# Two-layer encoder trunk on eight cores: the transposes of the normalised rows

## The diff under test

The eight TensorE transposes of a tile and VectorE's copy of them are gone, and with them the PSUM buffers `pT`. The SP engine issues eight transposing transfers for each tile instead, each of one 128x128 bf16 block from `xn` straight into `hT`. Each is issued after the tile's normalisation, behind the loads of x for the tile four further on. The groups of a key block wait until all transfers of their four tiles have landed, and VectorE writes a buffer `xn` again when the eight transfers that read it have landed. The matmul groups then run in plain order.

```diff
@@ -139,11 +139,11 @@
         d_xt = evs("d_xt", NX)
         d_ost = evs("d_ost", 4)
         e_sq, e_sqrt, e_rstd = ev("e_sq"), ev("e_sqrt"), ev("e_rstd")
-        e_xn, e_tr, e_hT = ev("e_xn"), ev("e_tr"), ev("e_hT")
+        e_xn = ev("e_xn")
         e_acc, e_evac, e_uz = ev("e_acc"), ev("e_evac"), ev("e_uz")
-        e_bn, e_ba = ev("e_bn"), ev("e_ba")
+        e_bn, e_ba, d_hT = ev("e_bn"), ev("e_ba"), evs("d_hT", 4)
         PROJ = [d_gpre, d_bgt, *d_wb, *d_xt, *d_ost,
-                e_sq, e_sqrt, e_rstd, e_xn, e_tr, e_hT, e_acc, e_evac, e_uz, e_bn, e_ba]
+                e_sq, e_sqrt, e_rstd, e_xn, *d_hT, e_acc, e_evac, e_uz, e_bn, e_ba]
 
 
         d_ln = evs("d_ln", 2)
@@ -237,7 +237,6 @@
                 xt = [sb(st, f"xt{i}", [128, D], F32) for i in range(NX)]
                 xn = [sb(st, f"xn{i}", [128, D], BF16) for i in range(4)]
                 junk = sb(st, "junk0", [128, D], F32)
-                pT = [ps(st, f"pT{i}", [128, 8, 128], BF16) for i in range(4)]
                 ssall = sb(st, "ssall", [128, nTW], F32)
                 rstdall = sb(st, "rstdall", [128, nTW], F32)
 
@@ -297,7 +296,9 @@
                 for s in range(4):
                     d_ost[s].count = len(range(s, n_ost, 4))
                 e_sq.count = e_sqrt.count = e_rstd.count = nTW
-                e_xn.count = e_tr.count = e_hT.count = nTW
+                e_xn.count = nTW
+                for s in range(4):
+                    d_hT[s].count = 8 * len(range(s, nTW, 4))
                 e_acc.count = e_evac.count = NG
                 e_uz.count = n_za
                 e_bn.count, e_ba.count = 4 * nTF, nTF
@@ -311,8 +312,17 @@
                     SP.e.dma_start(out=bgt[:], in_=bgt_d[l]).then_inc(*d_bgt.tick())
                     for j in range(4):
                         load_x(j)
-                    for j in range(4, nTW):
-                        load_x(j)
+                    def turn(j):
+
+                        SP.wait_ge(e_xn, j)
+                        for kc in range(8):
+                            SP.e.dma_start_transpose(out=hT[:, kc, j * 128:(j + 1) * 128],
+                                                     in_=xn[j % 4][:, kc * 128:(kc + 1) * 128]).then_inc(*d_hT[j % 4].tick())
+
+                    for j in range(4, nTW + 4):
+                        if j < nTW:
+                            load_x(j)
+                        turn(j - 4)
 
                     n_q = max(ost_of[g] for g in range(NG) if groups[g][1] == "q")
                     for n in range(n_q - 3, n_q + 1):
@@ -326,20 +336,13 @@
                             "(p r) e -> p r e", r=16)).then_inc(*d_vF.tick())
 
                 def pe_proj():
-                    def transposes(j):
-                        PE.wait_ge(e_xn, j)
-                        PE.wait_ge(e_hT, j - 4)
-                        for kc in range(8):
-                            t = PE.e.transpose(out=pT[j % 4][:, kc, :], in_=xn[j % 4][:, kc * 128:(kc + 1) * 128],
-                                               identity=ident[:])
-                        t.then_inc(*e_tr.tick())
-
                     def group(g):
                         b, kind, c, t = groups[g]
                         PE.wait_ge(d_wb[b % 3], b // 3)
                         PE.wait_ge(e_evac, g - 4)
                         if kind == "k":
-                            PE.wait_ge(e_hT, 4 * t + 3)
+                            for i in range(4):
+                                PE.wait_ge(d_hT[i], 8 * t + 7)
                         w, p = wb[b % 3], acc[g % 4]
                         for kc in range(8):
                             if kind in ("v", "gv"):
@@ -352,17 +355,7 @@
                         m.then_inc(*e_acc.tick())
 
                     PE.wait_ge(e_const, 3)
-                    for j in range(4):
-                        transposes(j)
-                    for tb in range(nBW):
-                        for c in range(4):
-                            group(tb * 8 + c)
-                        if tb + 1 < nBW:
-                            for j in range(tb * 4 + 4, tb * 4 + 8):
-                                transposes(j)
-                        for c in range(4):
-                            group(tb * 8 + 4 + c)
-                    for g in range(8 * nBW, NG):
+                    for g in range(NG):
                         group(g)
 
                 def act_proj():
@@ -417,23 +410,13 @@
                         DVE.wait_ge(e_rstd, j)
                         DVE.wait_ge(d_gpre, 0)
                         DVE.wait_ge(d_xt[j % NX], j // NX)
-                        DVE.wait_ge(e_tr, j - 4)
+
+                        DVE.wait_ge(d_hT[j % 4], 8 * (j // 4) - 1)
                         DVE.e.scalar_tensor_tensor(out=xn[j % 4][:], in0=xt[j % NX][:], scalar=rstdall[:, j:j + 1],
                                                    in1=gpre_bc[:], op0=ALU.mult, op1=ALU.mult).then_inc(*e_xn.tick())
 
-                    def copy_h(j):
-                        DVE.wait_ge(e_tr, j)
-                        DVE.e.tensor_copy(out=hT[:, :, j * 128:(j + 1) * 128], in_=pT[j % 4][:]).then_inc(*e_hT.tick())
-
-                    for j in range(4):
+                    for j in range(nTW):
                         norm(j)
-                    for j in range(4):
-                        copy_h(j)
-                    for tb in range(nBW - 1):
-                        for j in range(tb * 4 + 4, tb * 4 + 8):
-                            norm(j)
-                        for j in range(tb * 4 + 4, tb * 4 + 8):
-                            copy_h(j)
                     nz = 0
                     for b in range(2, NBLK):
                         if groups[first_g[b]][1] == "gv":
@@ -508,7 +491,7 @@
                 pool_proj()
                 proj_end = marks(PROJ)
 
-                banks_end = marks([e_evac, e_hT])
+                banks_end = marks([e_evac])
                 for x in PROJ:
                     x.close()
 
```

## The computation

```python
def hybrid_layer(x, ...):
    h = rms_norm(x, g_pre)              # x * rsqrt(mean(x^2) + eps) * g_pre
    proj = h @ w_in
    u_a, v_a, z_a, q_b, k_b, v_b, z_b, gate_a, gate_b = jnp.split(proj, SPLIT_OFFS, axis=-1)
    y_a = spatial_gating(gelu(u_a), gelu(v_a), ln_g, ln_b, w_s, b_s) * silu(z_a)
    y_b = mixture_of_dilations(q_b, k_b, v_b).reshape(B, S, 1024) * silu(z_b)
    m = sigmoid(gate_a + b_gate[:1024]) * (y_a @ w_pa) + sigmoid(gate_b + b_gate[1024:]) * (y_b @ w_pb)
    return x + rms_norm(m @ w_o, g_post)
```

## Where the time went without the edit

| | |
|---|---|
| time, median of 3 runs | 3326.2 us (3307.81 to 3330.77) |
| the profiled execution, its own time | 3313.03 us |
| span of its slowest core | 3311.7 us (the eight: 3287.1 to 3311.7) |
| mean granted TensorE clock of that core | 0.963 of full speed |
| PE busy | 2919.4 us (88%) |
| DVE busy | 1022.9 us (31%) |
| ACT busy | 1140.8 us (34%) |
| POOL busy | 1020.9 us (31%) |
| DMA | 415.05 MB in 315817 packets, mean 125 GB/s |
| queue of the SP transfers (q1) | 196720 packets, 193.08 MB, 19.7% of 16 engines |
| queue of the GpSimd transfers (q0) | 118848 packets, 218.86 MB, 26.9% |
| chain that ended last, by engine | PE 71%, DMA 9%, issue 6%, DVE 5%, ACT 4%, SP queue 2%, POOL 2% |

### One profiled run, no edit

How to read it: one execution, slowest core, us unless ns; L and a number is a source line. 1 busy time by engine, 2 the same in 40 slices (tenths; PEclk the granted TensorE clock), 3 DMA queues, 4 the chain that set the end, 5 groups by cost and what they waited for, 6 DMA issues and landing times.

```text
span 3311.7 us, 48274 instructions; the slowest of 8 cores (3287.1 to 3311.7 us)
## 1 busy us (share of the span) xinstructions
PE 2919.4 (88%) x15171; PEld 1429.6 (43%) x15470; DVE 1022.9 (31%) x1984; ACT 1140.8 (34%) x2071; POOL 1020.9 (31%) x1426
## 2 busy tenths in 40 slices
PE   5989899999999878885889949999999997885897
PEld 2434344444444445552444424444444444552443
DVE  3400000033111256665455324000032114674442
ACT  3523333333333356660000115333333334660001
POOL 1233233332111201114565522333332111114564
PEclk9999999999999999997999979999999998996999
DMA  7434533333221266627455255446443317748343
GB/s 189 149 90 105 139 102 102 102 102 88 64 64 52 70 153 165 163 67 220 137 171 198 102 149 176 108 103 146 115 114 88 75 53 161 200 119 230 120 154 105
DMA packets 315817, 415.05 MB, mean 125 GB/s; under 512 B 142998, under 2 KB 245582, under 8 KB 314288
## 3 DMA queue, kind: packets, MB, share of 16 engines
q0 software_dynamic: 118848, 218.86, 26.9%
q1 hardware_dynamic: 196720, 193.08, 19.7%
HBM read 340.78 MB, written 144.85 MB: 147 GB/s over the span
## 4 chain that ended last, share of the span: by engine, by line
PE 71%; DMA 9%; issue 6%; DVE 5%; ACT 4%; SPq 2%; POOL 2%; DVEq 0%; ACTq 0%; POOLq 0%
PE ps_acc L350 35%; PE ps_acc L346 12%; PE ps_pap L1153 7%; PE ps_rp L1165 4%; PE ps_pbp L1145 3%; PE ps_ops L805 2%; DMA sb_wb<-w_in 2%; ACT sb_pre L835 2%; PE ps_stp L756 2%; PE ps_den L809 1%; DVE sb_pre L876 1%; ACT sb_junk L373 1%; DMA v<-sb_ost 1%; POOL sb_pre L1277 1%; SPq L1069 1%
## 5 line engine op out<-in xcount | busy, mean ns | idle before, releaser
L350 PE MATMUL ps_acc<-sb_hT,sb_wb 128*128 128x512 bf16 x5889 | 1306.3, 381 | 43.4 <-ACT sb_ost L411 23.7
L350 PEld LDWEIGHTS ps_acc<-sb_hT,sb_wb 128*128 128x128 bf16 x6016 | 590.3, 98 | 753.6 <-issue 55.7
L411 ACT ACTIVATE sb_ost<-ps_acc 128x512 bf16<-128x512 f32 x544 | 318.9, 597 | 661.3 <-PE ps_acc L346 252.2
L346 PE MATMUL ps_acc<-sb_wb,sb_hT 128*128 128x512 bf16 x2132 | 471.9, 381 | 17.1 <-ACT sb_ost L411 14.6
L443 DVE BATCH_NORM_STATS2 sb_lnst<-sb_ost 128x6 f32<-128x512 bf16 x160 | 108.8, 692 | 995.8 <-ACT sb_ost L411 995.8
L835 ACT ACTIVATE sb_pre<-ps_stp 128x512 bf16<-128x512 f32 (+3 forms) x568 | 305.4, 550 | 222.7 <-PE ps_stp L758 87.3
L346 PEld LDWEIGHTS ps_acc<-sb_wb,sb_hT 128*128 128x128 bf16 x2176 | 213.2, 98 | 275.2 <-issue 21.7
L1153 PE MATMUL ps_pap<-sb_pre,sb_wpa 128*128 128x512 bf16 x1251 | 289.6, 381 | 17.8 <-POOL sb_pre L1277 16.2
L1193 ACT ACTIVATE sb_pre<-ps_rp 128x512 bf16<-128x512 f32 x80 | 47.8, 597 | 612.8 <-PE ps_rp L1165 612.8
L456 DVE TENSOR_TENSOR sb_ost<-sb_zt,sb_ust 128x512 bf16<-128x512 bf16 x160 | 67.9, 425 | 478.8 <-ACT sb_zt L397 463.2
L809 PE MATMUL ps_den<-sb_pre,sb_sel 128*128 128x128 bf16 (+5 forms) x1048 | 204.0, 272 | 3.8 <-ACT sb_oF L849 2.1
(11 more groups left out here) (104 smaller groups left out, 2829.0 us busy)
## 6 DMA issues: line engine op xcount, KB each, us to landing
sb_wb<-w_in POOLq DMA_DIRECT2D x48, 1024.0 KB, 9.8
gT<-sb_ost POOLq DMA_DIRECT2D x160, 128.0 KB, 2.0
gv<-sb_ost POOLq DMA_DIRECT2D x160, 128.0 KB, 2.1
uzT<-sb_ost POOLq DMA_DIRECT2D x160, 128.0 KB, 2.0
sb_gvt<-gv SPq DMA_DIRECT2D x40, 512.0 KB, 7.4
sb_pre<-uzT SPq DMA_DIRECT2D x20, 1024.0 KB, 13.4
sb_gtt<-gT SPq DMA_DIRECT2D x80, 256.0 KB, 3.7
sb_xt<-x SPq DMA_DIRECT2D x32, 512.0 KB, 7.1
```

The source lines that it names most:

```text
L346: m = PE.e.matmul(p[:], lhsT=hT[:, kc, t * 128:(t + 1) * 128], rhs=w[:, kc, :], start=(kc == 0), stop=(kc == 7))
L350: m = PE.e.matmul(p[:], lhsT=w[:, kc, cc * 128:(cc + 1) * 128], rhs=hT[:, kc, t * 512:(t + 1) * 512], start=(kc == 0), stop=(kc == 7))
L411: ACT.e.activation(out=o[:], in_=p[:], func=f).then_inc(*e_evac.tick())
```

## Timing with the edit

The kernel now needs 10.9% more time.

The changed kernel takes 3673.13 us (median of 5 runs) where the kernel before takes 3326.2 us: slower by about 347 us. Its profiled execution has a span of 3671.8 us on the slowest core, 360.1 us more than before. Some executions of every kernel here had the cores of one die at a lower granted clock and are some per cent longer; all ratios, and every time that is told of a single execution, are of the others, and by them the changed kernel takes 1.1086 of the time before (95% interval 1.1037 to 1.1135), some 360 us more.

A forecast was written before the change was run, and what follows sets the result against it. It took TensorE to bound the kernel where the change acts, with SP's issue at 0.63 us falling behind it: 26 us late in layer one and 20 us in layer two, +46 us, 3372 us, range 3290 to 3560 us.

The forecast's parts named there:

- The direction: Whole kernel: slower, by 46 us; chances were slower by over 1% 0.54, within 1% 0.27, faster by over 1% 0.19.
- the bound: Key stages: SP's issue of 256 transposing transfers in layer one and 192 in layer two would make TensorE wait.
- the price of one transposing issue: On SP: estimated at 0.63 us, one and a half times a plain transfer's 0.42 us; twice the price gave +140 us.
- the forecast's own formula: Layer one's last tile turned at 15 + 161 + 13 = 189 us, against TensorE's last key block at about 163 us.
- The factor of 1.75: Both key stages: layer one 26 us late, layer two, with three quarters of the tiles, 20 us.
- at a plain transfer's price: On SP: 0.42 us an issue, all done by 136 us, ahead of TensorE; the 37 us come in full, 3289 us.
- The gain of at most 37 us: Key blocks on TensorE: 7 + 5 blocks times 3.1 us saved, 1.1%, the first block's transposes being off the path.
- the 3.1 us a block: TensorE's key block of 17.1 us: transposes of 1.55 and 0.61 us and some 1 us waiting for the last normalised tile.

## Looking back

### Why the prediction was wrong

The forecast was 3372 us, slower by 46 us, in a range of 3290 to 3560 us; the kernel took 3673 us. The direction and the bound held, and the term that decided it, the price of one transposing issue, was mis-sized by a factor of two.

- **What bounds the stage.** It named SP's issue as the new bound of the key stage. That was right: the changed kernel's chain of waits spends 551 us on the one line that issues transposing transfers, and TensorE idled 457 us waiting for them. SP's issue of eight transposing instructions for each tile is the main cause of the 347 us.
- **The price of one issue, the step that failed.** No trace of the kernel before held a transposing transfer, and the forecast took one and a half times a plain one's 0.42 us, 0.63 us. The trace after shows 1.233 us in the median and 1.28 us from one to the next, twice that. The plain price was itself read from a small transfer of a bias table: with all eight blocks of a tile sent as plain transfers, each issue took 0.586 us and the kernel 3438 us. So transposing costs 2.1 times a plain one, and the plain price itself is 40% above the one taken.
- **The sum.** With 1.28 us in the forecast's own formula, layer one is done at 15 + 256 x 1.28 + 32 x 0.58 = 361 us (measured: 366.5 us, landing included) where TensorE began its last block at 163 us. 198 us times 1.75 for the two layers is 347 us, and 347 us were measured; that it agrees to the microsecond is chance, as the two profiled executions are 360 us apart. The factor of 1.75 was right: the two key stages lost 206 and 157 us.
- **A wait that the forecast put at nothing.** It held that at a plain transfer's price all tiles would be issued by 136 us, ahead of TensorE, and the kernel would take 3289 us. With plain transfers, which follow each other every 0.61 to 0.63 us, the price that was taken, it took 3438 us, some 125 us more than before and not 46 us. The forecast's own formula, at the 5.6 us that a tile cost SP there, gives 15 + 32 x 5.6 = 194 us, 31 us late, and 54 us for both layers. Of the rest, 43.7 us are waits of SP between tiles for one that is not yet normalised, because ScalarE squares it only behind key groups of the block before; the formula lets SP issue without a pause. The last 27 us or so were not taken apart. In the changed kernel this wait is hidden behind the slower issues, so it is no part of the 347 us.
- **The range.** Its upper end of 3560 us allows for about 1.05 us an issue, as 15 + 256 x 1.05 + 13 is 134 us late, times 1.75. A price that no row shows wanted a wider range on that side.
- **The gain of at most 37 us.** It was to come in full if SP kept ahead. It didn't come: with one transfer of 128x1024 a tile, which makes SP's issue cheap, the kernel took 3333 us and not 3289 us, as each block's last tile was normalised late and then landed some 7.6 us after its issue, and TensorE still waited. With the sums of squares a block earlier as well, it took 3301 us, and the kernel before, with TensorE's transposes and only that edit, took 3294 us. Of the 3.1 us a block, half was the wait for the normalised tile, which needs no transfers to go: in that last kernel a block comes every 15.6 us, against 17.1 us before and 14.0 us of matmuls. The transposes themselves cost 1.6 us a block, 19 us in all, and without them that goes into a later first matmul, 39.4 instead of 31.9 us in layer one, and into 5.13 us of waiting in an early block.
- **Not in the forecast.** TensorE's granted clock fell to 0.68 over the key stage, where it stood idle between blocks, and a block's matmuls took 15.7 to 16.9 us instead of 14.0. While SP sets the pace that hides behind the next wait; only the last block of each layer pays it, some 2 us each by these rows.

What the 1.28 us belong to is shown by four kernels that move the same rows: sixteen transfers of 64x128 a tile (1.228 us an issue, 4223 us), eight of 128x128 (1.233 us, 3673 us), one of 128x1024 (1.232 us at the least, 1.37 us in the median, 3333 us), and four transposing in alternation with four plain (1.240 us, 3544 us). It goes in the main by the instruction and hardly by the data: sixteen times the data raised the median from 1.23 to 1.37 us and the shortest from 1.09 to 1.23 us. A plain transfer of a block just ahead does not shorten it. One limit shows: of the issues of 128x1024, 23 of 56 took over 1.5 us, up to 9.75 us, and the mean was 2.25 us, against 9.9 us for eight issues of 1.24 us. The DMA engines agree that they were not the bound: the SP transfers' queue took 19.8% of 3671.8 us against 19.7% of 3311.7 us, 75 us more of all 16 engines, or 0.17 us for each of 448 transfers.

The Trainium skill, page "DMA: Bandwidth & Descriptors", section "Rules for kernel authors", says of many small transfers to coalesce them into one large one, since under 64 KB one pays mostly overhead. The runs agree: blocks of 32 KB issued in 1.23 us and a whole tile of 256 KB in 1.37 us, each in the median. The same page, in the section "Why a DMA increments its semaphore by 16 and not by 1", gives for what it calls previous generations 631 cycles of instruction time for a small transposing transfer from HBM and 512 for a plain one, and for 8,192 tiles transposed between SBUF and SBUF 262,144 cycles, with one push command for each tile. The ratio of the first two is 1.23, and by it the forecast would have been lower still; measured here, between SBUF and SBUF, are 1.24 us and 0.588 us, a ratio of 2.1. An issue time that grows in step with the amount turned is not seen either: from 64x128 to 128x1024 the shortest issue went from 1.09 to 1.23 us. The measurement decides.

### What to carry to other kernels

When transfers replace work of a busy engine, count their instructions first: issues per block times the price of one, against that block's time on the engine that sets the pace. Here 32 x 1.28 = 41 us stood against 14 us, and one instruction that covers the whole tile brought back 340 us. Then look at the latency: a transfer that lands 5 to 8 us after its issue must be started a stage earlier than the work that it replaces, and the first one of a stage can't be. Ask too what the new engine itself waits for between its instructions. And give the price of an instruction that no row shows a wide range: here 1.28 us stood against the 0.42 us of the one row that there was, three times as much.

### What was not expected of the hardware

The loads of x are the same instructions in both kernels, and yet take longer to issue among other transfers. The line of the loads in the kernel before, and in the one after, in ns:

```profile
...
L308 SPq DMA_DIRECT2D sb_xt<-x x32: 327/328/1449, 2.4 to 134.4; - x32
...
```

```profile
...
L309 SPq DMA_DIRECT2D sb_xt<-x x32: 334/577/2166, 2.5 to 313.2; - x32
...
```

Their median went from 328 to 577 ns, and to 576 ns among plain transfers between SBUF buffers, so it is not the transposing that does it; with one transfer of 128x1024 between two loads it was 580 ns. What does it was not tried. Also, issues of the 128x1024 transfer took from 1.23 up to 9.75 us, 2.25 us in the mean, while those of one 128x128 block took 2.5 us at the longest. The longest, 9.75 us, came with the 16 DMA engines at 1.02 of their share; but eight issues of 128x128 with the engines at 1.19 took 10.7 us, hardly more than the 10.0 us of later ones, so full engines alone are not shown as the cause.
